# Hybrid decoder trunk on eight cores: norm products at the layer boundaries moved from GpSimd to VectorE, and the new state taken from the first product

### What does this kernel compute?

```python
for layer in range(2):
    g = norm_gains[layer]
    a = rms_norm(h, g[0])
    y = attention(a) if layer == 0 else spatial_gating(a)     # with their output projections
    h = h + rms_norm(y, g[1])
    f = swiglu(rms_norm(h, g[2]), w_ffn_in[layer], w_ffn_out[layer])
    h = h + rms_norm(f, g[3])
# rms_norm(x, g) = x * rsqrt(mean(x*x) + eps) * g
```

### Which lines change?

GpSimd's `gains(b)` is gone. VectorE multiplies y by POST alone (`ygg`), then `pre_gain` multiplies that by PRE (`ygp`), which feeds `next_in`. The new state is `h = ygg * r + h`, in two halves from SBUF, in place of two products from PSUM and a sum. `h_gain` for boundary 0 stays on GpSimd; for boundaries 1 and 2 it is VectorE's (`gain_h`), placed among the lo splits. In boundary 0 the state now comes ahead of the lo splits. On ScalarE the square of h comes ahead of the last hi splits of the boundary. At boundary 3 both y products come ahead of the wait for the root.

```diff
-                def gains(b):
...
-                    pool.tensor_tensor(self.gains2[:, :], post[:, :], pre[:, :], ALU.mult).then_inc(q["gains_ready"], 1)
-                    pool.tensor_tensor(self.h_gain[:, :], self.h[:, :], pre[:, :], ALU.mult).then_inc(q["gains_ready"], 1)
...
-                gains(0)
+                pool.wait_ge(q["gain_landed"], 64)
+                pool.wait_ge(q["own_landed"], 16)
+                pool.wait_ge(q["pv_done"], HEADS)
+                pool.tensor_tensor(self.h_gain[:, :], self.h[:, :], self.gain[PRE[0]][:, :], ALU.mult
+                                   ).then_inc(q["h_gain_ready"], 1)
...
-                gains(1)
...
-                gains(2)
...
-                            pe.wait_ge(q["h_done"], 1)
+                            pe.wait_ge(q["hg_done"], 1)
...
-                        self.his(act, min(split + 3, after))
-                        self.his(act, min(split + 5, after))
+                        self.his(act, min(split + (4 if b else 3), after))
                         act.wait_ge(q["h_done"], b + 1)
                         act.activation(self.junk[:, :], self.h[:, :], ACT.Square, ...
+                        self.his(act, min(split + 5, after))
...
                     def y_gain(c):
                         dve.wait_ge(q["y_squared"], 2 * b + c + 1)
-                        return dve.tensor_tensor(self.ygg[:, part], y[c], gains[:, part], ALU.mult)
+                        link(dve, dve.tensor_tensor(self.ygg[:, halves[c]], self.ps[:, OUT_BANK[b] + c, :],
+                                                    self.gain[POST[b]][:, halves[c]], ALU.mult))
+                    def new_h(c):
+                        return dve.scalar_tensor_tensor(out=self.h[:, halves[c]], in0=self.ygg[:, halves[c]], scalar=r,
+                                                        in1=self.h[:, halves[c]], op0=ALU.mult, op1=ALU.add)
                     if b == 3:
+                        y_gain(0)
+                        y_gain(1)
+                        dve.wait_ge(q["rstd_ready"], 2 * b + 1)
                         for c in range(2):
+                            new_h(c).then_inc(q["h_done"], 1)
                         return
+                    def pre_gain(c):
+                        link(dve, dve.tensor_tensor(self.ygp[:, halves[c]], self.ygg[:, halves[c]],
+                                                    self.gain[PRE[b]][:, halves[c]], ALU.mult))
...
+                    if b == 0:
+                        dve.wait_ge(q["h_gain_ready"], 1)
+                    y_gain(0)
+                    pre_gain(0)
+                    y_gain(1)
+                    dve.wait_ge(q["rstd_ready"], 2 * b + 1)
                     next_in(0)
                     next_in(1)
                     feat_lo(b + 1, 0, self.hg)
                     feat_lo(b + 1, 1, self.hg)
-                    link(dve, y_gain(1))
+                    pre_gain(1)
                     next_in(2)
                     next_in(3)
                     feat_lo(b + 1, 2, self.hg)
                     feat_lo(b + 1, 3, self.hg)
-                    self.los(dve, min(split + 3, after))
...
-                    dve.tensor_tensor(self.h[:, :], self.yg[:, :], self.h[:, :], ALU.add).then_inc(q["h_done"], 1)
-                    self.los(dve, min(split + 4, after))
+                    if b:
+                        self.los(dve, min(split + 3, after))
+                    new_h(0)
+                    new_h(1).then_inc(q["h_done"], 1)
                     self.los(dve, min(split + 5, after))
+
+                def gain_h(b):
+                    if b == 2:
+                        dve.wait_ge(q["gain2_landed"], 48)
+                        dve.wait_ge(q["uv_hi"], 4)
+                    dve.wait_ge(q["h_done"], b)
+                    link(dve, dve.tensor_tensor(self.h_gain[:, :], self.h[:, :], self.gain[PRE[b]][:, :], ALU.mult))
...
+                self.los(dve, G_D0 + 6)
+                gain_h(1)
                 self.los(dve, G_GV + BOUNDARY_AHEAD)
...
                 self.los(dve, G_GO + LEAD + 1)
+                gain_h(2)
                 self.los(dve, G_F1 + BOUNDARY_AHEAD)
```

More of the change, by code:

```diff
@@ L201, in __init__ @@
         self.ygg = at("ygg", [P, D], F32, 138)
-        self.yg = at("yg", [P, D], F32, 142)
+        self.ygp = at("ygp", [P, D], F32, 142)
         self.hg = at("hg", [P, D], F32, 130)
-        self.gains2 = at("gains2", [P, D], F32, 178)
         self.h_gain = at("h_gain", [P, D], F32, 182)
@@ L245, in __init__ @@
                  "z_ready raised_soft soft_done soft_masked sub_done a_done a_masked pv_done logits_ready masked raised inverted ob_copied "
-                 "half_power turned_const col_mean y_eps mean_square scaled feat_hi feat_lo feat_turned feat_copied y_first y_squared gains_ready h_done h_squared rstd_ready hg_done "
+                 "half_power turned_const col_mean y_eps mean_square scaled feat_hi feat_lo feat_turned feat_copied y_first y_squared h_gain_ready h_done h_squared rstd_ready hg_done "
                  "gated mult_done f_hi f_lo f_turned fT_copied gelu_done "
@@ L522, in _ @@
                     self.pool_los(pool, G_WO + h // 2, G_WO + h // 2 + 1)
-                def gains(b):
-                    post, pre = self.gain[POST[b]], self.gain[PRE[b]]
-                    if b == 0:
-                        pool.wait_ge(q["gain_landed"], 64)
-                        pool.wait_ge(q["own_landed"], 16)
-                        pool.wait_ge(q["pv_done"], HEADS)
-                    else:
-                        pool.wait_ge(q["h_done"], b)
-                    if b == 2:
-                        pool.wait_ge(q["gain2_landed"], 48)
-                        pool.wait_ge(q["uv_lo"], 4)
-                    pool.tensor_tensor(self.gains2[:, :], post[:, :], pre[:, :], ALU.mult).then_inc(q["gains_ready"], 1)
-                    pool.tensor_tensor(self.h_gain[:, :], self.h[:, :], pre[:, :], ALU.mult).then_inc(q["gains_ready"], 1)
                 sums = itertools.count(1)
@@ L1456, in boundary @@
                     after = min(last_group + 1 + AHEAD, GROUPS)
-                    y = [self.ps[:, OUT_BANK[b] + c, :] for c in range(2)]
                     r = self.stat(2 * b, 3)
-                    if b < 3:
-                        dve.wait_ge(q["gains_ready"], 2 * b + 2)
-                    gain, gains = self.gain[POST[b]], self.gains2 if b < 3 else self.gain[POST[b]]
+                    halves = [slice(c * HALF, (c + 1) * HALF) for c in range(2)]
                     def y_gain(c):
-                        part = slice(c * HALF, (c + 1) * HALF)
@@ L1465, in y_gain @@
                         dve.wait_ge(q["y_squared"], 2 * b + c + 1)
-                        return dve.tensor_tensor(self.ygg[:, part], y[c], gains[:, part], ALU.mult)
-                    link(dve, y_gain(0))
-                    dve.wait_ge(q["rstd_ready"], 2 * b + 1)
+                        link(dve, dve.tensor_tensor(self.ygg[:, halves[c]], self.ps[:, OUT_BANK[b] + c, :],
[3 more added lines that the diff above has]
+                                                        in1=self.h[:, halves[c]], op0=ALU.mult, op1=ALU.add)
@@ L1470, in boundary @@
                     if b == 3:
+                        y_gain(0)
+                        y_gain(1)
+                        dve.wait_ge(q["rstd_ready"], 2 * b + 1)
                         for c in range(2):
-                            part = slice(c * HALF, (c + 1) * HALF)
-                            if c:
-                                link(dve, y_gain(1))
-                            dve.scalar_tensor_tensor(out=self.h[:, part], in0=self.ygg[:, part], scalar=r, in1=self.h[:, part],
-                                                     op0=ALU.mult, op1=ALU.add).then_inc(q["h_done"], 1)
+                            new_h(c).then_inc(q["h_done"], 1)
@@ L1477, in boundary @@
                         return
+                    def pre_gain(c):
+                        link(dve, dve.tensor_tensor(self.ygp[:, halves[c]], self.ygg[:, halves[c]],
+                                                    self.gain[PRE[b]][:, halves[c]], ALU.mult))
                     def next_in(c):
-                        dve.scalar_tensor_tensor(out=quarter(self.hg, c), in0=quarter(self.ygg, c), scalar=r,
+                        dve.scalar_tensor_tensor(out=quarter(self.hg, c), in0=quarter(self.ygp, c), scalar=r,
@@ L1492, in boundary @@
                     feat_lo(b + 1, 3, self.hg)
-                    self.los(dve, min(split + 3, after))
-                    for c in range(2):
-                        part = slice(c * HALF, (c + 1) * HALF)
-                        ins = dve.scalar_tensor_tensor(out=self.yg[:, part], in0=y[c], scalar=r, in1=gain[:, part],
-                                                       op0=ALU.mult, op1=ALU.mult)
-                    link(dve, ins)
-                    dve.tensor_tensor(self.h[:, :], self.yg[:, :], self.h[:, :], ALU.add).then_inc(q["h_done"], 1)
```

(9 more changed lines are left out.)

### What does the profiler show before the change?

One profiled execution on the slowest core, in us unless ns is written; L12 is line 12 of the kernel. 1 busy time (PEld: TensorE's weight loads), 2 busy tenths in 40 slices (PEclk: granted clock), 3 DMA queues, 4 the chain that ended last, 5 costly groups with the idle time before them and its releaser, 6 DMA issues.

```text
span 524.7 us, 7365 instructions; the slowest of 8 cores (520.9 to 524.7 us)
## 1 busy us (share of the span) xinstructions
PE 467.8 (89%) x2904; PEld 243.6 (46%) x2904; DVE 438.2 (84%) x495; ACT 334.9 (64%) x357; POOL 134.5 (26%) x93
## 2 busy tenths in 40 slices
PE   2999999997999699977899998798977999899995
PEld 1555556743454466543344433443443454444442
DVE  3947999879878999786779887897999987999993
ACT  5854653464364589856457666767756696878951
POOL 4910894743033087017000000120005012000000
PEclk9999999999799889999899999898998999999998
DMA  7968862020220226895999999988989999999941
GB/s 220 332 190 249 280 234 82 2 91 0 81 81 0 81 81 207 285 299 182 255 333 290 334 343 347 345 288 279 295 290 322 345 343 352 317 334 342 346 184 40
DMA packets 19633, 122.00 MB, mean 233 GB/s; under 512 B 2448, under 2 KB 3600, under 8 KB 6160
## 3 DMA queue, kind: packets, MB, share of 16 engines
q1 hardware_dynamic: 19456, 121.54, 69.7%
q10 hardware_dynamic: 144, 0.00, 0.0%
HBM read 120.88 MB, written 0.52 MB: 231 GB/s over the span
## 4 chain that ended last, share of the span: by engine, by line
PE 50%; DVE 25%; ACT 9%; DMA 8%; issue 4%; POOL 3%; POOLq 0%; SPq 0%; ACTq 0%; DVEq 0%
DVE w_lo L301 14%; PE ps L334 7%; PE ps L335 7%; PE ps L336 7%; DMA w_stage<-weights 6%; ACT w_hi L295 4%; PE ps L596 3%; PE ps L789 2%; PE ps L762 2%; DVE cum L1378 2%; PE ps L341 2%; PE ps L343 2%; PE ps L342 2%; PE ps L660 2%; PE ps L658 2%
## 5 line engine op out<-in xcount | busy, mean ns | idle before, releaser
L301 DVE TENSOR_TENSOR w_lo<-w_stage,w_hi 128x2048 bf16<-128x2048 f32 (+1 forms) x91 | 210.1, 2346 | 21.3 <-ACT w_hi L295 21.2
L295 ACT ACTIVATE w_hi<-w_stage 128x2048 bf16<-128x2048 f32 (+1 forms) x101 | 187.6, 1890 | 20.4 <-DMA w_stage<-weights 20.3
L334 PE MATMUL ps<-w_hi,featT 128*128 128x512 bf16 x256 | 98.7, 386 | 7.9 <-ACT featT L1139 3.3
L335 PE MATMUL ps<-w_lo,featT 128*128 128x512 bf16 x256 | 99.1, 387 | 0.0
L336 PE MATMUL ps<-w_hi,featT 128*128 128x512 bf16 x256 | 98.8, 386 | 0.0
L301 POOL TENSOR_TENSOR w_lo<-w_stage,w_hi 128x2048 bf16<-128x2048 f32 x12 | 49.1, 4090 | 18.4 <-ACT w_hi L295 18.1
L550 POOL TENSOR_SCALAR small<-small 128x1 f32<-128x1 f32 x4 | 4.7, 1170 | 190.2 <-ACT junk L1176 190.2
L334 PEld LDWEIGHTS ps<-w_hi,featT 128*128 128x128 bf16 x256 | 25.4, 99 | 38.4 <-ACT featT L1139 4.2
L1318 DVE TENSOR_SCALAR_CACHE_REDUCE junk<-score,small 128x1024 bf16<-128x1024 f32 x31 | 39.6, 1278 | 1.0
L336 PEld LDWEIGHTS ps<-w_hi,featT 128*128 128x128 bf16 x256 | 25.5, 99 | 31.2 <-issue 1.8
L335 PEld LDWEIGHTS ps<-w_lo,featT 128*128 128x128 bf16 x256 | 25.3, 99 | 27.6 <-issue 1.8
(11 more groups left out here) (208 smaller groups left out, 893.8 us busy)
## 6 DMA issues: line engine op xcount, KB each, us to landing
w_stage<-weights SPq DMA_DIRECT2D x102, 1024.0 KB, 10.4
xT<-xT SPq DMA_DIRECT2D x8, 512.0 KB, 10.3
gain<-gains SPq DMA_DIRECT2D x7, 512.0 KB, 10.3
w_idx<-w_idx SPq DMA_DIRECT2D x8, 194.0 KB, 10.0
sw<-spatial_w SPq DMA_DIRECT2D x1, 1024.0 KB, 10.5
v_gain<-v_rows SPq DMA_DIRECT2D x1, 1024.0 KB, 12.0
v_bias<-v_rows SPq DMA_DIRECT2D x1, 1024.0 KB, 14.0
vis<-hidden SPq DMA_DIRECT2D x1, 512.0 KB, 20.5
```

Of the source, the lines that this page charges most:

```text
L295: eng.activation(hi, src, ACT.Copy).then_inc(self.hi_done, 1)
L301: eng.tensor_tensor(self.w_lo[SLOT_OF[g]][:, a:b], self.stage[STAGE_OF[g]][:, a:b], self.w_hi[SLOT_OF[g]][:, a:b], ALU.subtract).then_inc( ...
L334: pe.matmul(out, x_hi, hi, start=first, stop=False)
L335: pe.matmul(out, x_hi, lo, start=False, stop=False)
```

### What were the times without the change?

| | us |
|---|---|
| median of 3 runs (lowest, highest) | 526.07 (525.76, 526.32) |
| the profiled execution | 526.44 |
| its span on core 3, the slowest | 524.7 |
| spans of the eight cores | 523.9, 523.1, 521.5, 524.7, 521.7, 520.9, 523.4, 521.1 |
| mean granted TensorE clock, cores 0 to 7 | 0.962 to 0.972 of full |
| busy on core 3: TensorE / VectorE / ScalarE / GpSimd | 467.8 / 438.2 / 334.9 / 134.5 |
| 91 lo splits on VectorE | 210.1, mean 2.346 |

### Did it help?

The kernel now needs 1.6% less time.

The changed kernel takes **517.24 us** (median of 4 runs, 516.95 to 518.03) against 526.20 for the kernel before on the same chip: a ratio of 0.9836, with a 95% interval of 0.9820 to 0.9851. The forecast was 517.2. The profiled execution took 516.95 us with a span of 515.2 on core 3 (before: 526.44 and 524.7). Medians and ratios leave out executions in which the cores of one die ran slow at a lower clock; with these in, as some of the expectations quote them, the medians of e3, e4, e9, e10 and e12 are 523.07, 516.36, 515.15, 516.06 and 514.39.

What follows compares the result with a forecast made beforehand. No single engine bounds the kernel: its end is a chain passing between engines at each boundary. Terms 1 to 5 sum to -9.75 us, the clock allowance makes it -8.9, giving 517.2 us for the median; range 513.0 to 521.8.

Steps and rivals of the forecast that it cites:

- Term 1: Boundary 0: TensorE's 4.99 us wait and 1.68 us lower-clock loss go, the new product adds 0.84; -5.83 us.
- The clock allowance: Boundary 0: longer gap ahead of the FFN's first features may drop TensorE's clock; half of one drop charged, +0.85 us.
- Term 2: Boundary 1: earlier gelu, TensorE's 2.17 us wait shrinks to 0.6 without a clock drop, split 56 earlier; -1.96 us.
- Term 3: Output projection up to boundary 2: unstretched splits nearly offset by returning idle time and VectorE's h_gain; about -0.1 us.
- Term 4: Behind boundary 2: two state products replace two PSUM products and a sum, split 77 ends earlier; -1.2 us.
- Term 5: The end: both y products precede the root, so the second state half follows the first directly; -0.65 us.
- Rival B: Boundaries 1 and 2: splits hold GpSimd's roots, terms 2 and 4 become +0.5 and -0.2; 520.7 us, chance 0.15.
- Rival C: From 293 us: loads cannot start earlier, transfers take back term 1; 522.2 to 523 us, chance 0.12.
- D: Tail: the ring of five staging buffers sets the pace, added VectorE work delays everything; +3.55, 529.6 us, chance 0.05.
- E: More gain: no clock drop at boundary 0 or behind uv transposes, projection not held up; 512.5 to 514 us, chance 0.11.

Runs made afterwards that it cites:

- e3: Changed kernel with lo splits 19 and 20 ahead of the state at boundary 0 and GpSimd's two products put back behind it: 522.97 us.
- e4: Changed kernel with five more filling products on TensorE ahead of boundary 2 (19 in place of 14): 515.89 us.
- e9: e4 with boundary 2's h_gain moved to GpSimd and split 21 early at boundary 0: 515.06 us.
- e10: e9 with 7 more filling matmuls ahead of boundary 0's transposes and 13 more ahead of boundary 1's: 514.81 us.
- e12: e9 with 13 more filling matmuls ahead of boundary 1's transposes only: 514.15 us, ratio 0.9775.
- e1: Changed kernel with GpSimd's two 128x1024 products put back behind boundary 0, boundary 1's h_gain leaving VectorE: 518.57 us.
- e6: e4 with h_gain for boundary 2 moved from VectorE to GpSimd, behind the last lo part of uv: 515.65 us.
- e2: Changed kernel with lo splits 19 and 20 ahead of the new state again at boundary 0: 519.08 us.
- e7: e2 with hi split 21 ahead of ScalarE's square of the state and lo split 21 right behind the new state: 517.11 us.
- e11: Changed kernel with 7 more filling matmuls ahead of boundary 0's transposes: 518.10 us.

### Why was the prediction right, and where it was not?

The total was right: 517.24 against 517.2. Of its terms not all were, and that the errors cancelled is luck. The means over the eight cores that stand below add up to -8.60, where -8.9 was forecast: terms 2 and 4 brought 1.5 us less than forecast, term 1 0.3 more, and the 0.85 charged for the clock was not needed.

- **Term 1, forecast -5.83: right.** From y0 to y1 the eight cores' mean fell by 6.12 us, of which y0-g made 6.18, and the transfer-bound g-y1, which repeats only to 0.65, grew by 0.06; core 3 alone shows -7.24, of which 1.25 is its own g-y1. e1 to e3 show the mechanism, with one thing that the prediction did not see: either half of the edit alone brings 4.6 to 5.6 of the 5.8 us, since both feed on one slack. The forecast slack of 2.7 us was 1.62. One step missed: the forecast has `sg` 0 at 237.1, with the root, and counts no table load ahead of it. The load (1.28 us) started only at 237.16, when TensorE's block 0 was done, so `sg` 0 came at 238.45. The slack swallowed that.
- **The clock allowance, forecast +0.85: wrong.** The lower clock did fall at boundary 0, on seven of eight cores, but in front of a wait that hides it. The prediction charged the event and not what stands behind it.
- **Term 2, forecast -1.96: right for core 3** (split 56 came 1.91 us nearer to y1; the gelu 0.55 where 0.67 was forecast; a gap of 0.35 where 0.6 was). The mean is -1.26: in the kernel before the lower clock behind this gap was there on cores 0, 3 and 6 only, and in the changed kernel the lower clock 3 us behind y1 lasts 6.8 us and not 3.4 on cores 4, 5 and 7 (before on 1 and 4), which gained only 0.63, 0 and 0.29 us.
- **Term 3, forecast -0.1: right in sum.** From split 56 to the first `hg` of boundary 2 core 3 moved by +0.02 and the mean by -0.10. The lower clock, which the forecast left out here, fell behind the transposes of the gating unit's product (a gap of 2.11 us in both) on seven cores, where it had been three; q1-y2 is 69.15 to 69.40 on these and 68.70 on the eighth. e6 shows that the choice inside it was worth 1.31 us.
- **Term 4, forecast -1.2: the step that failed.** Split 77 came 0.04 us nearer on core 3, 0.39 on average; 1.47 on cores 4 and 5, which kept their clock. The order of the state was indeed better. But TensorE's wait in the projection, 1.60 us for lo split 65 before, is 0.70 for lo split 67, while VectorE, with `h_gain` ahead of five splits in a row, could not bring the first y product as far forward. TensorE reaches its fillers 0.89 us ahead of that product (411.05 and 411.94), where it was 0.11 (420.79 and 420.90), and the first `hg` comes 2.17 us behind the product, where it was 1.98. So the 14 fillers (3.29 us) ran out and the gap ahead of the transposes grew by 0.97, from 0.34 to 1.31 us. e4 closes it and gives 1.08 back. The prediction looked at the first `hg` of this boundary and not at TensorE's own arrival.
- **Term 5, forecast -0.65: right,** -0.73.

Rival B is refuted: the power took 0.57 us at boundaries 1 and 2 on all cores, though it ended only 0.08 us ahead of the next split (345.68 and 345.76), where 0.2 was forecast. Its rule was right all the same. A split beside GpSimd's product took 3.56 us where it takes 2.29 (e6), and two took 7.30 (e1); the Trainium skill (SBUF — State Buffer, "Who interferes with whom") says that a VectorE instruction with two SBUF inputs contends with a GpSimd one that reads SBUF, and the trace agrees. Rival C is refuted by g-y1, 74.07 before and 74.13 after. D is refuted by the same piece. E had no lower clock at boundary 0; it fell there and cost nothing, and at boundary 2 it came where there had been none.

What stays open: why the lower clock falls on some cores and not on others with the same gaps, why the late loads of e2 cost on only half of its cores, and how much of the spread of the medians comes from where y0 falls on each core.

### What carries over to other kernels?

When work leaves an engine, follow every engine to its own next wait: here one engine's relief let another arrive early at a point where it had nothing to do, and the idle gap cost a lower clock. A cost that two edits remove together may be one slack; undo them singly before one of them is kept or credited. Before a late result is blamed, look at what is queued behind the engine that waits for it: in e7 the gates are later still than in e2, and with split 21 and its load early 2 us come back. And fillers are not free: the number that closes a gap on one core held up another, which came to them 0.7 us later (e6).

### What was unexpected in the hardware?

- Behind a gap of 1.31 us and one of 0.37 TensorE ran at the lower clock on six of eight cores at boundary 2, while behind gaps of 2.06, 0.37 and 2.07 at boundary 0 it did not on core 7.
- The same lower clock, 3.4 us long, was free at boundary 0 when it began 4 to 6 us behind y0, ahead of a wait that swallowed it, and cost 1.69 us when it began 10 to 11 us behind y0, behind that wait (e6, e7, e10, e11, e12).
- ScalarE's table load (1.28 us) takes over the wait of the activation behind it: 237.16 with 1.38 us of idle time ended by TensorE. At boundary 2, with nothing to wait for, it starts at 430.69, right behind a hi split that ends at 430.67.
- GpSimd's 128x1024 product took 2.35 us at 389.79 (e6), beside a split for only part of it, and 4.40 us in the middle of splits (e1).
